# Splitting all expert weights on VectorE, with the down product copied out by ScalarE and the second gate applied in the last stage

### What does this kernel compute?

```python
def expert_block(args):
    xb, e = args
    return (jax.nn.silu(xb @ w_gate[e]) * (xb @ w_up[e])) @ w_down[e]

ys = lax.map(expert_block, (xs, block_e)).reshape(n_slots, d)
out = jnp.zeros((n, d), t.dtype).at[slot_tok].add(ys * slot_w[:, None].astype(t.dtype))
...
x = x + gate2[:, None, :] * hierarchical_moe(...)
return rms_norm(x, norm_f_g)
```

### What does the change do?

GpSimd makes no low halves in the expert stage any more and is left with the gathers; VectorE makes all six. The down product is copied from PSUM into y by ScalarE, without the gate, at the place where ScalarE already issued the store. The product with gate2 is done in the last stage by VectorE, on the weighted sum of the two rows of each token.

```diff
--- before.py
+++ after.py
@@ -1550,7 +1550,7 @@
             mm.then_inc(rows_found, 1)
 
-def experts_phase(nc, ins, const, gate2, tables, h2_dram, y_dram):
+def experts_phase(nc, ins, const, tables, h2_dram, y_dram):
 
 
@@ -1565,7 +1565,6 @@
     HALF = KD * F // 2
     PIECES = 6
     GATE, UP, DOWN = (0, 1), (2, 3), (4, 5)
-    ON_POOL = (3, 5)
     with ExitStack() as stack:
         s = Scope(nc, stack, "moe")
         raw = s.sb("raw", [P, PIECES, HALF])
@@ -1665,25 +1664,13 @@
                 pool.nop(nofuse=True)
                 pool.indirect_dma_start(h[u][:], None, h2_dram, bass.IndirectOffsetOnAxis(ap=row[u][:], axis=0)).then_inc(h_loaded[u], 16)
 
-            def split_down(n):
-                with pool.If(is_new(pool, n)):
-                    split_low(pool, DOWN[1], ordinal(pool, n))
-
             def work(n, u, i, first, last):
-                if not first:
-                    split_down(n - 1)
                 if not last:
                     gather(n + 2, u, i + 1)
-                    with pool.If(is_new(pool, n + 1)):
-                        split_low(pool, UP[1], ordinal(pool, n + 1))
-
-            for c in ON_POOL:
-                pool.sem_inc(low_done[c], 1)
+
             gather(0, 0, 0)
             gather(1, 1, 0)
-            split_low(pool, UP[1], 1)
             more = all_blocks(pool, work)
-            split_down(2 * more + 1)
 
             pool.wait_ge(h_loaded[0], 16 * more + 32)
             pool.nop(nofuse=True)
@@ -1799,7 +1786,11 @@
                 act.wait_ge(down_done, n + 2)
                 act.copy(act_hT[0][:].rearrange("p k t -> p (k t)"), turned2[:]).then_inc(act_hT_high, 1)
 
-            def store(n, u):
+            def store(n, u, i):
+                act.wait_ge(down_done, n + 3)
+
+                act.wait_ge(stored[u], 16 * i + 16)
+                act.copy(y[:, u], down[:]).then_inc(y_done, 1)
                 act.wait_ge(y_done, n + 2)
                 act.dma_start(y_dram[ds(n * P, P), :], y[:, u]).then_inc(stored[u], 16)
 
@@ -1815,7 +1806,7 @@
                     copy_hT(n + 1, 1 - u)
                     split_gate_up(n + 1)
                 if not first:
-                    store(n - 1, 1 - u)
+                    store(n - 1, 1 - u, i - 1 + u)
 
             for u in range(2):
                 act.sem_inc(stored[u], 16)
@@ -1825,7 +1816,7 @@
             more = all_blocks(act, work)
             copy_act_hT(2 * more + 1)
             split_down(2 * more + 1)
-            store(2 * more + 1, 1)
+            store(2 * more + 1, 1, more)
             for u in range(2):
                 act.wait_ge(stored[u], 16 * more + 32)
 
@@ -1835,7 +1826,9 @@
         def _(dve):
             def split_down(n):
                 with dve.If(is_new(dve, n)):
-                    split_low(dve, DOWN[0], ordinal(dve, n))
+                    o = ordinal(dve, n)
+                    for c in DOWN:
+                        split_low(dve, c, o)
 
             def split_piece(n, pieces):
                 with dve.If(is_new(dve, n)):
@@ -1853,12 +1846,6 @@
                 dve.wait_ge(act_hT_high, n + 1)
                 dve.tensor_tensor(act_hT[1][:].rearrange("p k t -> p (k t)"), turned2[:],
                                   act_hT[0][:].rearrange("p k t -> p (k t)").bitcast(F32), ALU.subtract).then_inc(act_hT_low, 1)
-
-            def take(n, u, i):
-                dve.wait_ge(down_done, n + 3)
-
-                dve.wait_ge(stored[u], 16 * i + 16)
-                dve.tensor_tensor(y[:, u], down[:], gate2[:], ALU.mult).then_inc(y_done, 1)
 
             def work(n, u, i, first, last):
                 if not first:
@@ -1876,12 +1863,10 @@
                     dve.wait_ge(turn2_done, n)
                 dve.tensor_tensor(act_h[:], gated[:], up[:], ALU.mult).then_inc(act_done, 1)
                 if not last:
-                    split_piece(n + 1, UP[:1])
-                if not first:
-                    take(n - 1, 1 - u, i - 1 + u)
+                    split_piece(n + 1, UP)
 
             dve.memset(zero[:], 0.0).then_inc(zero_set, 1)
-            for c in GATE + UP[:1] + DOWN[:1]:
+            for c in GATE + UP + DOWN:
                 dve.sem_inc(low_done[c], 1)
             dve.sem_inc(hT_low, 1)
             dve.sem_inc(gated_done, 1)
@@ -1889,15 +1874,14 @@
             dve.sem_inc(act_hT_low, 1)
             dve.sem_inc(y_done, 1)
             copy_hT(0, 0)
-            for c in GATE + UP[:1]:
+            for c in GATE + UP:
                 split_low(dve, c, 1)
             more = all_blocks(dve, work)
             copy_act_hT(2 * more + 1)
             split_down(2 * more + 1)
-            take(2 * more + 1, 1, more)
-
-
-def final_phase(nc, ins, const, weight, slot, x2_dram, y_dram, out):
+
+
+def final_phase(nc, ins, const, gate2, weight, slot, x2_dram, y_dram, out):
 
     with ExitStack() as stack:
         s = Scope(nc, stack, "fin")
@@ -1908,7 +1892,8 @@
         g, junk = s.sb("g", [P, D]), s.sb("junk", [P, D])
         ssq, rms, rstd = s.sb("ssq", [P, TILES]), s.sb("rms", [P, TILES]), s.sb("rstd", [P, TILES])
         x_loaded, y_loaded, g_loaded, stored = s.sems("x_loaded", B), s.sems("y_loaded", B), s.sem("g_loaded"), s.sems("stored", B)
-        first_done, sum_done, x3_done, ssq_done = s.sem("first_done"), s.sem("sum_done"), s.sem("x3_done"), s.sem("ssq_done")
+        first_done, sum_done, gated_done = s.sem("first_done"), s.sem("sum_done"), s.sem("gated_done")
+        x3_done, ssq_done = s.sem("x3_done"), s.sem("ssq_done")
         rms_done, rstd_done, res_done = s.sem("rms_done"), s.sem("rstd_done"), s.sem("res_done")
         block = stack.enter_context(nc.Block())
 
@@ -1960,6 +1945,8 @@
                 dve.wait_ge(first_done, t + 1)
                 dve.scalar_tensor_tensor(yb[u][:], yb[u][:], weight[:, 1, t:t + 1], ya[u][:], ALU.mult, ALU.add).then_inc(sum_done, 1)
                 dve.wait_ge(sum_done, t + 1)
+                dve.tensor_tensor(yb[u][:], yb[u][:], gate2[:], ALU.mult).then_inc(gated_done, 1)
+                dve.wait_ge(gated_done, t + 1)
                 dve.wait_ge(x_loaded[u], 16 * (t // B + 1))
                 dve.tensor_tensor(x[:, u], x[:, u], yb[u][:], ALU.add).then_inc(x3_done, 1)
 
@@ -2018,8 +2005,8 @@
                   for name, n in (("expert", BLOCKS + 1), ("new", BLOCKS + 1), ("ordinal", BLOCKS + 1), ("blocks", 2))}
         tables["rows"] = s.sb("slot_rows", [P, BLOCKS + 1], U32)
         dispatch_phase(nc, const, logits, weight, slot, tables)
-        experts_phase(nc, ins, const, gate2, tables, h2_dram, y_dram)
-        final_phase(nc, ins, const, weight, slot, x2_dram, y_dram, out)
+        experts_phase(nc, ins, const, tables, h2_dram, y_dram)
+        final_phase(nc, ins, const, gate2, weight, slot, x2_dram, y_dram, out)
 
 _INS = ["x", "c", "norm1_g", "norm2_g", "w_ada", "b_ada", "w_in", "pool_w", "pool_scale", "w_branch_sb",
```

### Where does the old version spend its time?

How to read it: one execution, slowest core, us unless ns; L and a number is a source line. 1 busy time by engine, 2 the same in 40 slices (tenths; PEclk the granted TensorE clock), 3 DMA queues, 4 the chain that set the end, 5 groups by cost and what they waited for, 6 DMA issues and landing times. The chain is left out here.

```text
span 2908.9 us, 38971 instructions
## 1 busy us (share of the span) xinstructions
PE 2497.8 (86%) x11726; PEld 1895.2 (65%) x11727; DVE 1701.6 (58%) x1602; ACT 1246.9 (43%) x1792; POOL 820.5 (28%) x512
## 2 busy tenths in 40 slices
PE   4969989989899889999998899398999899998850
PEld 2747547456466478787786788386777677776640
DVE  5744755746646654544443444666677856778828
ACT  3523754645646633332322222154454543455515
POOL 1000101001000043435351100055455544655533
PEclk7989999999899999999999999599999999999985
DMA  7334113022030165555553443287578865768789
GB/s 254 133 109 109 35 43 92 26 63 66 19 91 23 34 195 177 154 179 158 180 159 124 161 158 130 82 318 260 198 283 331 282 238 216 283 272 314 277 299 386
DMA packets 232927, 502.38 MB, mean 173 GB/s; under 512 B 20098, under 2 KB 136834, under 8 KB 208131
## 3 DMA queue, kind: packets, MB, share of 16 engines
q1 hardware_dynamic: 190244, 364.34, 36.7%
q0 software_dynamic: 28384, 103.82, 10.3%
q10 hardware_dynamic: 14208, 33.04, 2.9%
HBM read 416.74 MB, written 84.41 MB: 172 GB/s over the span
## 5 line engine op out<-in xcount | busy, mean ns | idle before, releaser
L1655 DVE TENSOR_TENSOR moe_low<-moe_raw,moe_high 128x2048 fp32r<-128x2048 f32 x128 | 451.5, 3546 | 92.6 <-ACT moe_high L1768 92.6
L1655 POOL TENSOR_TENSOR moe_low<-moe_raw,moe_high 128x2048 fp32r<-128x2048 f32 x64 | 313.1, 4892 | 418.5 <-ACT moe_high L1768 417.9
L1768 ACT CAST moe_high<-moe_raw 128x2048 fp32r<-128x2048 f32 x192 | 355.2, 1910 | 38.1 <-issue 33.3
L862 DVE TENSOR_TENSOR_SCAN att_prod<-att_stay,att_prod,all_causal 128x512 f32<-128x512 f32 x192 | 241.4, 1311 | 45.2 <-ACT att_stay L760 45.1
L672 PEld LDWEIGHTS att_turned<-all_ident,att_prod 128*128 128x128 f32 x1088 | 123.2, 148 | 160.7 <-DVE att_prod L862 127.2
L963 PE MATMUL mix_gate_ps<-mix_hT_high,mix_wg_high 128*128 128x512 f32 x512 | 201.8, 394 | 27.2 <-DVE mix_hT_low L1073 17.5
L805 DVE TENSOR_TENSOR att_piece_low<-att_x,att_piece_high 128x512 fp32r<-128x512 f32 x128 | 88.4, 692 | 226.2 <-ACT att_piece_high L724 225.5
L1702 PE MATMUL moe_down<-moe_high,moe_act_hT_high 128*128 128x512 f32 x352 | 153.2, 435 | 67.7 <-issue 63.9
L1800 ACT CAST moe_act_hT_high<-moe_turned 128x512 fp32r<-128x512 f32 x44 | 25.8, 587 | 431.9 <-DVE moe_y L1861 229.2
L672 PE MATMUL att_turned<-all_ident,att_prod 128*128 128x128 f32 x1088 | 170.4, 295 | 43.4 <-DVE att_prod L862 39.9
L769 ACT COPY att_prodT<-att_turned 128x512 f32<-128x512 f32 (+3 forms) x320 | 156.0, 531 | 111.5 <-PE att_turned L672 110.6
(11 more groups left out here) (287 smaller groups left out, 5750.1 us busy)
## 6 DMA issues: line engine op xcount, KB each, us to landing
moe_raw<-in_w_exp_gate SPq DMA_DIRECT2D x64, 1024.0 KB, 7.9
moe_raw<-in_w_exp_up SPq DMA_DIRECT2D x64, 1024.0 KB, 8.7
moe_raw<-in_w_exp_down SPq DMA_DIRECT2D x64, 1024.0 KB, 5.6
att_x<-hT_rows SPq DMA_DIRECT2D x128, 256.0 KB, 3.2
mix_raw_g<-in_w_in SPq DMA_DIRECT2D x64, 512.0 KB, 4.0
y_rows<-moe_y ACTq DMA_DIRECT2D x44, 512.0 KB, 8.0
mix_raw_mod<-in_w_ada POOLq DMA_DIRECT2D x32, 512.0 KB, 5.3
y_rows<-moe_zero SPq DMA_DIRECT2D x21, 512.0 KB
```

What stands on the lines that cost most here:

```text
L862: dve.tensor_tensor_scan(prod[:, n % PROD_RING, h, 0:m * P], stay[:, n % 2, h, 0:m * P], mask, start, ALU.mult, ALU.max).then_inc(prod_don ...
L1655: eng.tensor_tensor(low[:, c], raw[:, c], high[:, c].bitcast(F32), ALU.subtract).then_inc(low_done[c], 1)
L1768: act.copy(high[:, c], raw[:, c]).then_inc(high_done[c], 1)
```

### How long did it take before?

| | |
|---|---|
| median of 3 runs | 2913.51 us (2908.12 to 2915.43) |
| the profiled execution | 2910.83 us, span 2908.9 us |
| TensorE matmul | 2497.8 us busy, 86% |
| VectorE | 1701.6 us busy, 58% |
| ScalarE | 1246.9 us busy, 43% |
| GpSimd | 820.5 us busy, 28% |
| mean granted TensorE clock | 0.926 |

### What happened to the run time?

New time over old: 0.9636, so faster.

The changed kernel takes 2806.16 us (median of 4 runs, 2803.41 to 2808.24), the kernel before 2911.92 us (median of 4, 2908.12 to 2915.43): ratio 0.9636, 95% interval 0.9621 to 0.9651. The time fell by 106 us; 2843 us was predicted, with a range of 2815 to 2880.

The account below looks back on a forecast made before the run. The prediction took TensorE to set the expert stage's pace, about 18.5 us a block, some 815 us for 44 blocks. Its terms, -64 -15 -10 +15 +4 = -70, gave 2843 us, range 2815 to 2880.

Parts of the forecast that it names:

- TensorE sets the pace, and its wait ahead of the down product, 63.9 us, goes: Expert stage: TensorE needs about 18.5 us a block; nearly all of its 64 us idle ahead of the down product goes.
- The wait is late twice, by GpSimd's result and by ScalarE's copy behind y: Second down piece: GpSimd ends its low half late; ScalarE's copy of turned activations waited 229.2 us for VectorE's y.
- VectorE's 192 subtractions cost about 440 us in place of 451.5: Expert stage, VectorE: from 128 subtractions of 3546 ns, 451.5 us, to 192 of about 2.3 us, some 440 us.
- The rival: VectorE's subtraction stays near 3.5 us, slowed by transfers or ScalarE, not GpSimd; about 2960 us; chance of slower 0.04.
- About 15 us of slow clock: Expert stage, TensorE: perhaps 15 us of granted clock lost behind the pauses goes.
- 10 us of late gathers: Expert stage: perhaps 10 us of late gathers goes.
- Transfers take back 15 us in runs of new experts: Expert stage, runs of new experts: 7.3 MB a block at 388 GB/s is 18.8 us, so transfers take back some 15.
- The last stage costs 4 us more, hidden under its transfers: Last stage: 16 added multiplications of 1.2 us, mostly hidden under its transfers, cost +4 us.

### Why was the prediction wrong in size?

The main cause of the measured 106 us is that TensorE, which sets the pace of the expert stage, had 81.9 us of idle time there and was busy for 35.5 us more than the same matmuls need at full clock without pauses, and both fell to zero. What made it wait was a chain through y, the down product as it is taken out of PSUM. GpSimd and VectorE subtracted side by side, and VectorE's subtraction took up to 7.1 us in place of 2.3, so y, next in VectorE's list, came late. ScalarE would not copy the next turned activations before y was out, the down weights were split after that, and the down product waited. With the splits alone moved to VectorE the kernel took 2842.85 us, and with the taking of y alone moved to ScalarE 2864.53, both beside 2917.22 for the kernel before; with both moved it took 2806.16, beside 2911.92. In the stretch from the first to the last transpose of the hidden activations:

| | length, us | TensorE idle | longer busy | of it slow clock | last stage |
|---|---|---|---|---|---|
| before | 898.7 | 81.9 | 35.5 | 27.4 | 89.8 |
| splits alone | 824.1 | 34.0 | 8.8 | 1.7 | 89.4 |
| y alone | 838.6 | 37.3 | 20.0 | 13.7 | 100.0 |
| both (the change) | 781.3 | 0.0 | 0.0 | 0.0 | 99.8 |

(idle: length less busy; longer busy: busy less 781.3; slow clock: half of TensorE's busy time in the intervals that the clock's record has at half speed.) Alone the parts save 74.6 and 60.1 us there; together 117.4, less than their sum, because each removes part of the same wait. Neither is the whole cause: without any subtraction on GpSimd, y still stood behind two of VectorE's own, and 34.0 us of idle time stayed.

Point by point:

1. *TensorE sets the pace, and its wait ahead of the down product, 63.9 us, goes.* Right: 0 is left of it but a wait of some 3 us in the last block, which lies outside the stretch in both kernels. TensorE's own time was put at 18.5 us a block; after, it was 18.2 (781.3 us for 43 blocks).
2. *The wait is late twice, by GpSimd's result and by ScalarE's copy behind y.* Right, but the shares were left open. With GpSimd's subtractions kept and only y moved, the wait fell from 63.9 to 4.6 us, so GpSimd's result is hardly late by itself. With y kept and all splits moved, 24.0 us of it stayed; with only the down piece taken from GpSimd, 44.7. So the path through y is the larger one (59.3 us went with it, 39.9 with the splits), though the two overlap and can't be added. That moving the splits alone would bring the whole gain, as one theory had it, was wrong (2795 to 2815 us expected, 2842.85 measured).
3. *VectorE's 192 subtractions cost about 440 us in place of 451.5.* Right: 431.0 us, 2284 ns each. The rival, that transfers or ScalarE slow them, is out: with six subtractions a block on VectorE, ScalarE and the transfers busier than before and GpSimd without any, the mean was 2284 ns; with zeros subtracted on GpSimd at the old places it was 3396 ns and the kernel took 2967.34 us. That is also near the 2960 us that the prediction gave for VectorE's subtraction staying near 3.5 us: the price held, its condition didn't. The Trainium skill, page "SBUF — State Buffer", section "SBUF: two separate sides", says that VectorE and GpSimd share one pair of ports as an exclusive lock, which a VectorE instruction with two SBUF inputs needs against a GpSimd instruction that reads SBUF, and that whichever starts first has it. The size agrees: 7.12 us is close to 2.29 plus GpSimd's 4.60. The order doesn't, and here the records decide: VectorE's began 0.35 us before GpSimd's, and it was VectorE's that ended late.
4. *About 15 us of slow clock.* Wrong in size, and this is the first step that failed: slow clock had cost 27.4 us, and TensorE's longer busy time was 35.5 us in all, the other 8.1 us being a term that the prediction didn't have. The trace of before had the numbers: the granted clock of the stretch was 0.96, and 4% of 899 us is 36, of which only the part counts in which TensorE was busy. Its timeline shows the slow clock behind a pause of 3.23 us ahead of the down product, TensorE's matmuls of 512 columns by start and length:

```profile
2316.60 0.39 PE L1703 MATMUL moe_down<-moe_low,moe_act_hT_high 128*128 128x512 f32 x1
2316.83 0.49 PE L1704 MATMUL moe_down<-moe_high,moe_act_hT_low 128*128 128x512 f32 x1
2317.12 0.63 PE L1702 MATMUL moe_down<-moe_high,moe_act_hT_high 128*128 128x512 f32 x1
2317.55 0.63 PE L1703 MATMUL moe_down<-moe_low,moe_act_hT_high 128*128 128x512 f32 x1
2317.97 0.63 PE L1704 MATMUL moe_down<-moe_high,moe_act_hT_low 128*128 128x512 f32 x1
```

   The starts go from 0.23 us apart to 0.43 about 1.2 us after the pause had ended, and the granted clock there was 0.50: the 1.2 GHz level in place of 2.4. "TensorE: Matmul & The Clock Gate" of the Trainium skill, section "HAM oscillation — how this bites in real kernels", describes a kernel whose pauses for data cost twice, once as waiting and once as half clock after it; here that is 81.9 and 27.4 us.
5. *10 us of late gathers.* Somewhat low: the wait for gathered rows was 17.4 us, and all of it went.
6. *Transfers take back 15 us in runs of new experts.* Wrong: 0. After, a hundred microseconds with the transfers' share at 0.97 has TensorE busy in every one of them:

```profile
2160.00:2260.00 100.00, 100.00 (x465) 82.15 (x464) 83.63 (x53) 75.08 (x55) 14.95 (x12) 1.00 0.97 380
```

   This is the second step that failed. The prediction set 18.8 us of transfers against 18.5 us of matmuls in a block; 0.3 us a block is 10 us even over all 32 blocks that bring weights, so its own figures don't give 15. The other 12 blocks bring none, over the whole stretch the transfers' share was 0.80, and the code issues the gate and up loads two blocks ahead. How much of the slack each of these gives, no run took apart.
7. *The last stage costs 4 us more, hidden under its transfers.* Wrong in kind: 10.0 us. After its first rows had come, VectorE had 11.6 us of idle time in this stage, and the change gave it 18.75 us more work. It came round every 5.10 us without a pause, the transfers' share fell from 0.95 to 0.85, and VectorE became what bounds the stage. The kernels with gate2 in the last stage took 99.8 and 100.0 us there, those without 89.8 and 89.4.

The sum as it should have been: -64 - 35.5 - 17.4 + 0 + 10 = -107. The direction and the wait that it named held. What failed is the size of two terms, slow clock and longer busy time put at 15 us where 35.5 went, and transfers put at +15 where they took back nothing. These 35 us together are why the time fell below the range. The gathers (7 us too low) and the last stage (6 us too low) nearly cancel each other, which is luck.

### What carries over to other kernels?

When the engine that sets the pace has pauses, price them twice: by its idle time, and by its busy time in the intervals at the slower clock (in the kernel before 81.9 and 27.4 us). Before splitting a job between VectorE and GpSimd, look at how long VectorE's own instruction takes beside GpSimd's; here 128 subtractions with help cost VectorE more than 192 without. And work moved to a stage that seems bound by transfers is hidden only as far as the engine has idle time there after its first input has come; here that was at most 11.6 us for 18.75 us of work, and the stage grew by 10.0.

### What did the runs show of the hardware?

A subtraction of 128x2048 on VectorE took 2284 ns alone and up to 7135 ns beside one on GpSimd. Which of the two is late isn't told by whose record begins first: in the pair of 7.12 us VectorE's record begins 0.35 us ahead of GpSimd's, and yet GpSimd took its usual 4.60 us and VectorE ended last. Small work of GpSimd pays as well: its copy of 128 row numbers took 1959 ns in the mean before and 523 ns after. What in GpSimd's copy is drawn out this way, no run took apart.
